# Another order of work in the first mixing stage: masking ahead of copy and norm on VectorE, transposes last on TensorE

**Profiler page.** The page is one execution under the profiler, slowest core; times in us unless marked ns, Lnnn a source line. Parts: engine busy times, 40 slices in busy tenths (PEclk is TensorE's granted clock), DMA queues, the critical chain, the costliest instruction groups (busy, mean ns, idle before and its releaser), DMA issues. The chain is left out here.

```text
span 2902.1 us, 35718 instructions
## 1 busy us (share of the span) xinstructions
PE 2833.4 (98%) x14586; PEld 2396.8 (83%) x14586; DVE 1762.6 (61%) x2639; ACT 1127.9 (39%) x1684; POOL 150.1 (5%) x172
## 2 busy tenths in 40 slices
PE   9989999999899999999989999999999999999999
PEld 7648888888468888889956999999999975788887
DVE  6668866677678767766666565335534137664563
ACT  5255424443445424342255333223323236543342
POOL 0101000010110000100020100000010002100001
PEclk9999999999999999999999999999999999999999
DMA  5203242243122242325610111121121121222322
GB/s 206 109 15 109 98 134 103 94 132 121 46 73 85 94 140 101 121 106 206 229 48 30 59 66 66 56 73 61 61 60 62 66 96 53 74 102 85 112 84 84
DMA packets 84180, 269.95 MB, mean 93 GB/s; under 512 B 9264, under 2 KB 12208, under 8 KB 83632
## 3 DMA queue, kind: packets, MB, share of 16 engines
q1 hardware_dynamic: 84016, 267.66, 26.8%
HBM read 265.52 MB, written 2.10 MB: 92 GB/s over the span
## 5 line engine op out<-in xcount | busy, mean ns | idle before, releaser
L1006 PE MATMUL PS<-HH,WH 128*128 128x512 f32 (+1 forms) x3032 | 998.2, 366 | 7.8 <-ACT RSTD L521 1.8
L1006 PE MATMUL PS<-HH,WL 128*128 128x512 f32 (+1 forms) x3032 | 991.6, 364 | 0.0
L1006 PE MATMUL PS<-HL,WH 128*128 128x512 f32 (+1 forms) x3032 | 991.3, 364 | 0.0
L851 DVE TENSOR_TENSOR WL<-STAGE,WH 128x1024 fp32r<-128x1024 f32 (+2 forms) x420 | 482.5, 1150 | 491.4 <-ACT WH L845 491.1
L845 ACT ACTIVATE WH<-STAGE 128x1024 fp32r<-128x1024 f32 (+2 forms) x420 | 407.5, 973 | 625.7 <-DMA STAGE<-in_w_down 275.1
L1006 PEld LDWEIGHTS PS<-HH,WH 128*128 128x128 f32 x3032 | 558.2, 188 | 80.4 <-issue 4.0
L1006 PEld LDWEIGHTS PS<-HL,WH 128*128 128x128 f32 x3032 | 559.1, 188 | 65.6 <-issue 2.2
L1006 PEld LDWEIGHTS PS<-HH,WL 128*128 128x128 f32 x3032 | 559.1, 188 | 64.1
L1006 PE MATMUL PS<-GH,WL 128*128 128x512 f32 (+1 forms) x880 | 294.7, 367 | 0.0
L1006 PE MATMUL PS<-GH,WH 128*128 128x512 f32 (+1 forms) x880 | 294.7, 367 | 0.0
L1006 PE MATMUL PS<-GL,WH 128*128 128x512 f32 (+1 forms) x880 | 294.7, 367 | 0.0
(11 more groups left out here) (230 smaller groups left out, 2478.8 us busy)
## 6 DMA issues: line engine op xcount, KB each, us to landing
STAGE<-in_w_up SPq DMA_DIRECT2D x176, 512.0 KB, 3.2
MODBUF<-in_w_mod SPq DMA_DIRECT2D x96, 512.0 KB, 4.1
STAGE<-in_w_in SPq DMA_DIRECT2D x84, 512.0 KB, 3.3
STAGE<-in_w_down SPq DMA_DIRECT2D x64, 384.0 KB, 3.1
STAGE<-in_w_down SPq DMA_DIRECT2D x64, 320.0 KB, 2.9
STAGE<-in_w_out SPq DMA_DIRECT2D x32, 512.0 KB, 4.5
BM<-in_na_bias SPq DMA_DIRECT2D x24, 256.0 KB, 2.5
CR<-in_const_ret SPq DMA_DIRECT2D x2, 1152.0 KB, 5.2
```

The lines of the kernel that those rows point to most:

```text
L851: dve.tensor_tensor(WL[unit.slot][:, 0:size], STAGE[unit.slot][:, 0:size], WH[unit.slot][:, 0:size].bitcast(F32), ALU.subtract).then_inc(w ...
L1006: ins = pe.matmul(self.acc(tile, col, tn), w[:, c:c + P], r[:, k, t0:t0 + tn], start=(k == 0 and m == 0), stop=(k == seg.kc - 1 and m == 2))
```

**Old kernel.**

- time, median of 3 runs: 2902.73 us (2902.14 to 2902.93)
- profiled execution, its own time: 2903.92 us
- span of that execution: 2902.1 us
- TensorE (PE) busy: 2833.4 us, 98%
- VectorE (DVE) busy: 1762.6 us, 61%
- ScalarE (ACT) busy: 1127.9 us, 39%
- GpSimd (POOL) busy: 150.1 us, 5%
- PE busy in 140 to 150 us of the span, inside the first call of `mix1`: 7.76 of 10 us
- PE busy in 180 to 190 us: 8.22 of 10 us
- mean granted clock in 125 to 200 us / in 760 to 830 us: 0.91 / 0.98

**Reference program.**

```python
s = jnp.einsum('bnqkgd,bnskd->bnkgqs', qb, kk) * (D ** -0.5)
s = jnp.where(valid[None, :, None, None], s, -jnp.inf)
mx = jnp.maximum(jnp.max(s, axis=-1, keepdims=True), sink)
p = jnp.exp(s - mx)
denom = jnp.sum(p, axis=-1, keepdims=True) + jnp.exp(sink - mx)
o = jnp.einsum('bnkgqs,bnskd->bnqkgd', p / denom, vv)
...
# mLSTM, one chunk
s = jnp.einsum('bhtd,bhsd->bhts', q_, k_) * w_intra
num = (w_inter[..., None] * jnp.einsum('bhtd,bhde->bhte', q_, C)
       + jnp.einsum('bhts,bhse->bhte', s, v_))
den = w_inter * jnp.einsum('bhtd,bhd->bht', q_, n) + jnp.sum(s, axis=-1)
```

**Change tried.** On TensorE, a step's slot began with the attention's product `mixed(a - 1)`, then the mLSTM's `summed(s)` and `weights_summed(s)`, the transposes `turn(a)`, the scores and the key scores. Now the mLSTM's products come first, then `mixed(a - 1)`, the scores, the key scores, and `turn(a)` last. On VectorE, a step was `weigh`, `normed(a)`, `store_rows(a - 1)`, `masked_max(a + 1)`; now `masked_max(a + 1)` comes behind `weigh`, and `normed(a)` is last. ScalarE's and GpSimd's queues are as they were, and no instruction is added or left out.

```diff
@@ TensorE
                         if s >= U:
                             idle(pe, 2, 2)
-                        if 1 <= a <= U:
-                            mixed(a - 1)
                         if s < U:
                             summed(s)
                             if s % 2:
                                 weights_summed(s)
+                        if 1 <= a <= U:
+                            mixed(a - 1)
+                        if 0 <= a < U - 2:
+                            scores(a + 2)
+                        if s % 2 and s + 1 < U:
+                            key_scores(s + 1)
                         if 0 <= a < U:
                             if s >= U:
                                 idle(pe, 2, 2)
                             turn(a)
-                        if 0 <= a < U - 2:
-                            scores(a + 2)
-                        if s % 2 and s + 1 < U:
-                            key_scores(s + 1)
                         prepare(s)
@@ VectorE
                         if s < U:
                             weigh(s)
-                        if 0 <= a < U:
-                            normed(a)
-                        if 1 <= a <= U:
-                            store_rows(a - 1)
                         for n in rotated_at.get(s - 1, ()):
                             rotated(n)
                         if 0 <= a + 1 < U:
                             masked_max(a + 1)
+                        if 1 <= a <= U:
+                            store_rows(a - 1)
+                        if 0 <= a < U:
+                            normed(a)
```

**Outcome.** New time over old: 0.9983, so close to no change.

| | before | after |
|---|---|---|
| time, median | 2902.39 us (16 runs, 2899.85 to 2904.63) | 2897.27 us (16 runs, 2895.76 to 2900.09) |
| span of the profiled execution | 2902.1 us | 2897.5 us |
| that execution's own time | 2903.92 us | 2899.23 us |

The ratio is 0.9983, 95% interval 0.9977 to 0.9990: 5.1 us faster, where 2890 us (2880 to 2899) was forecast. So the direction held and the size did not: 5 us came where 13 us was forecast.

A forecast was written before the change was run, and what follows sets the result against it. A loop over VectorE, ScalarE and TensorE, not any engine's work, sets the step; 6 us in ten steps plus 0.5 in each of the last three, some 7 a stage, 14 for both, taken as 13: 2890 us, range 2880 to 2899.

The forecast's parts named there:

- the loop that set the step: Attention pipeline: product, its copy, masking, exponentials, ScalarE's copy of the transposes, next product; one turn 3.98 us.
- The new loop: Attention step after the change: transposes, ScalarE's copy, product, copy, reciprocal and scaling, hand-overs; about 3.2 us.
- I expect 3.4 in place of 4.0 in ten steps, 6 us for a stage: Ten attention steps of a stage: each shrinks from 4.0 to 3.4 us, 6 us a stage.
- near 4.5: Every second step where blocks are 512 wide: TensorE's own queue holds the step near 4.5 us.
- In the last three, only draining, 0.5 each: Last three steps of a stage, which only drain: a gain of 0.5 us each.
- where VectorE also splits the next matrices, almost nothing: Steps in which VectorE also splits the next matrices: almost no gain.
- the way to the other side: Late transposes, and splits delaying masking and scores: a step grows 0.2 us, kernel 2909 us; slower by over 0.2%: 0.04.
- Part of the first stage runs at a lower granted clock: First stage: TensorE's own time weighs more at the lower clock, so 13 us taken instead of 14.

**Why the prediction was wrong.**

The main cause of the measured outcome: the change takes masking and exponentials out of the loop that set the step, and that is worth about 3.0 us in the ten steps 3 to 13 of a stage (39.1 us at full clock before, 36.1 us after), half of the 6 us forecast (a step, counted by s from 0, is taken from one start of VectorE's weighing, line 1613, to the next), since four of the ten steps, in which TensorE was busy for 15 of some 16.7 us, gained only 0.2 us together. Behind these steps, where another 1.5 us was forecast, up to 0.8 us was lost, because VectorE's splits for the next matrices (lines 851 and 444, which split weights and rows into two parts for the large product behind the stage) now stand ahead of the masking. With the splits alone moved into the last three steps the kernel took 2890.7 us instead of 2897.3 us. That this lies within a microsecond of the forecast is luck: the edit also takes VectorE's load out of the steps before, which the forecast didn't count on.

**That the loop, not the work, sets the step, and that the change breaks it: right in the narrow steps, not in all ten.** The four narrow steps from 3 to 7 became 13.03 us; before, they took 15.90 and 16.01 us, or 15.1 us at full clock, so the order was worth 0.5 us each, where 0.6 us was forecast. The new loop reads 3.36 us from one start of the transposes (line 1387) to the next, where about 3.2 was added up. Both halves are needed for it: with VectorE's new order alone the kernel took 2906.6 us, as VectorE then waits for scores and key scores behind the transposes, and with TensorE's alone 2919.6 us, as the masking then stands in the transposes' chain. The Trainium skill, "Perfetto Trace Analysis", "Tensor Engine Instruction (MATMUL, LD_WEIGHTS)", says that VectorE and ScalarE take their queue strictly in order, while TensorE can only pull weight loads ahead; these two runs agree, since mere places in the queues made the kernel 4 and 17 us slower.

**"I expect 3.4 in place of 4.0 in ten steps, 6 us for a stage": this step failed; it was about 3.0 us.** Steps 3 to 9 gave 2.8 us, near 0.5 us each. Steps 9 to 13, with the widest sums of the weights and two mean squares, went from 16.80 to 16.58 us and gave 0.2 us: the loop had little to give there, as TensorE was busy 14.84 us of them before and 15.02 us after. The prediction did see that TensorE would hold the wide steps "near 4.5", but let that into the average too lightly, and left out the mean squares, 1.05 us of TensorE in each of steps 9 and 10. That TensorE's work sets two of these four steps was shown by cutting the sums of the weights in them: 0.64 and 0.43 us less work made them 0.65 and 0.42 us shorter. For the other two it is read from the trace alone.

**"In the last three, only draining, 0.5 each; where VectorE also splits the next matrices, almost nothing": the first half failed too.** At full clock the steps from 13 to 15 went from 9.76 to 9.30 us, almost nothing, as forecast. From the weighing of step 15 to the stage's last product, though, the kernel after took 17.35 us at a granted clock of 0.90, where the kernel before took 16.08 us at 1.00 and 16.22 us at 0.79: more instead of 1.5 us less. The prediction took the splits as load that is the same before and after. It did not ask on which side of the masking they stand. The delay that it named as the way to the other side, splits that hold up masking and scores, was real, but only at the stage's end. With the splits moved into the last three steps of the stage the stretch from step 13 to the last product was 22.8 us instead of 26.65 and 27.48 us; with them one place later, behind the masking, 25.14 us. So the place ahead of the masking makes 1.5 us of the first stage's 3.8 us (some 0.5 us of it may be the half clock), and the splits' own time in those steps the other 2.3 us. What the old order would gain by moved splits was not tried. From one of the last four products to the next, the kernel after took 5.57, 4.15 and 3.98 us in its first call; the latter two gained nothing, as the kernel before had 4.12 and 3.32 us at full clock. There TensorE's idle matmuls and mean squares stand between transposes and product; that was read from the trace and not tried. The forecast's sum is also rounded down: 6 us and 1.5 us are 7.5 us a stage, not "some 7".

**"Part of the first stage runs at a lower granted clock": too small a part of the clock's play.** The kernel after had half-clock stretches in other places than before: none in the first thirteen steps of either stage, which makes 0.8 and 0.9 us of what its profiled execution gained there, 10 us of it at the second stage's end, and one more in the second model's mixing stage, in which 1.6 us of the gain were gone. So 4.0 us in the first stage and 2.3 us in the second, less these 1.6 us, make the 4.6 us by which the profiled spans differ. Whether the other executions gained and lost in the same places is open, as they have no trace; their medians differ by 5.1 us, close to twice the 3.0 us less 0.3 to 0.8 us that the order gives a stage by the estimates above.

**What to carry to other kernels.**

When two orders in two queues are changed to break a loop, follow each released instruction past the end of its own step: "first in the next step" is also "behind everything that ends this one", and work that was harmless behind it (here, splits for the next stage) becomes a wait ahead of it. Add the gain up by kinds of steps, not by an average: where one engine was busy 14.8 of 16.8 us, breaking the loop returned 0.05 us a step instead of 0.5. Compare stretches at the same granted clock before giving their difference to the change: here over a fifth of the gain read in ten steps was the clock's. And put work for the next stage where its engine idles, in the draining steps.

**What the runs showed of the hardware that was not expected.**

The same 3.4 us at the half clock cost very different times. In the changed kernel with the splits moved into the last steps, the step from 3 to 4 is the same in both stages, except for the clock; its windows (length, busy us and instructions of PE, PEld, DVE, ACT and POOL, granted clock, DMA share, GB/s):

```profile
137.56:142.53 4.97, 4.75 (x19) 1.77 (x16) 2.45 (x7) 3.47 (x11) 0.29 (x1) 0.66 0.01 3
751.50:754.88 3.38, 3.24 (x18) 1.42 (x17) 2.44 (x7) 3.21 (x11) 0.29 (x1) 1.00 0.03 7
```

At a granted clock of 0.66, that is 3.4 us at 1.2 GHz, the step took 1.59 us more than at 1.00, where TensorE was busy 3.24 of 3.38 us. In the kernel before, which waited more, a stretch in the same place cost 0.75 us over two steps (7.86 us instead of 7.11 us). At the end of the stage, where TensorE waited up to 1.80 us for VectorE's scaling, the kernel with the splits one place later took 18.07 us from the weighing of step 15 to the last product in both calls, at 1.00 and at 0.91. The Trainium skill, "TensorE: Matmul & The Clock Gate", "Terms", puts the penalty of a throttled stretch at its length times the share of the clock that is missing, 1.7 us for 3.4 us at half clock: an estimate by that page, which the pair of windows, 1.59 us, agrees with. The other two comparisons, 0.75 us and nothing, lie below it, as there TensorE had waits to spare.
